# Five more weight places split ahead for the recurrence, reordered block boundaries, and pre-norm squares added on DVE

**Trace summary.** How to read it: one execution, slowest core, us unless ns; L and a number is a source line. 1 busy time by engine, 2 the same in 40 slices (tenths; PEclk the granted TensorE clock), 3 DMA queues, 4 the chain that set the end, 5 groups by cost and what they waited for, 6 DMA issues and landing times.

```text
span 1581.4 us, 23771 instructions
## 1 busy us (share of the span) xinstructions
PE 1467.2 (93%) x9888; PEld 1269.3 (80%) x9888; DVE 896.2 (57%) x1483; ACT 722.1 (46%) x1164; POOL 120.2 (8%) x141
## 2 busy tenths in 40 slices
PE   4999999999999998999999889988999979799997
PEld 2676766787877766778888889878999969799997
DVE  4455663435444535785566467775665377856642
ACT  4433332533324345545543554664444459644442
POOL 0100000000000030000000021011221010122200
PEclk9999999999999999999999899999999999899999
DMA  8433333122222261222344454434656544356651
GB/s 333 129 107 133 108 133 107 54 80 80 81 93 80 69 254 56 91 84 78 134 133 134 147 207 160 134 107 140 188 189 189 162 146 150 119 173 187 187 187 54
DMA packets 58841, 212.56 MB, mean 134 GB/s; under 512 B 6448, under 2 KB 7728, under 8 KB 58736
## 3 DMA queue, kind: packets, MB, share of 16 engines
q1 hardware_dynamic: 57408, 205.29, 39.2%
q0 software_dynamic: 1328, 5.77, 1.2%
HBM read 209.98 MB, written 1.05 MB: 133 GB/s over the span
## 4 chain that ended last, share of the span: by engine, by line
PE 79%; DVE 12%; ACT 6%; DMA 2%; issue 1%; SPq 1%; POOL 0%; ACTq 0%; DVEq 0%; POOLq 0%
PE B L650 51%; PE B L1077 7%; PE B L668 6%; DVE WL L1865 3%; PE B L794 3%; ACT WH L1274 2%; DMA RAW<-wstream 2%; PE B L1060 1%; PE B L1088 1%; PE B L874 1%; DVE M L2297 1%; PE B L680 1%; PE B L988 1%; PE B L861 1%; DVE X L2304 1%
## 5 line engine op out<-in xcount | busy, mean ns | idle before, releaser
L1865 DVE TENSOR_TENSOR WL<-RAW,WH 128x1024 fp32r<-128x1024 f32 x336 | 412.0, 1235 | 394.0 <-ACT WH L1274 393.2
L650 PE MATMUL B<-XH,WH 128*128 128x256 f32 (+1 forms) x1632 | 521.2, 319 | 7.2 <-DVE WL L1865 2.8
L650 PE MATMUL B<-XL,WH 128*128 128x256 f32 (+1 forms) x1632 | 504.1, 309 | 0.0
L650 PE MATMUL B<-XH,WL 128*128 128x256 f32 (+1 forms) x1632 | 504.0, 309 | 0.0
L1274 ACT ACTIVATE WH<-RAW 128x1024 fp32r<-128x1024 f32 x336 | 346.0, 1052 | 112.3 <-DMA RAW<-wstream 112.1
L650 PEld LDWEIGHTS B<-XH,WH 128*128 128x128 f32 x1632 | 311.0, 191 | 35.5 <-issue 11.3
L650 PEld LDWEIGHTS B<-XL,WH 128*128 128x128 f32 x1632 | 310.8, 190 | 21.7 <-issue 6.0
L650 PEld LDWEIGHTS B<-XH,WL 128*128 128x128 f32 x1632 | 310.7, 190 | 17.1
L668 PE MATMUL B<-XH,WH 128*128 128x256 f32 (+1 forms) x208 | 73.8, 355 | 32.6 <-DVE XL L2309 20.4
L1077 PE MATMUL B<-HH,WL 128*128 128x256 f32 x304 | 85.3, 280 | 0.0
L1077 PE MATMUL B<-HL,WH 128*128 128x256 f32 x304 | 85.2, 280 | 0.0
(11 more groups left out here) (317 smaller groups left out, 2427.9 us busy)
## 6 DMA issues: line engine op xcount, KB each, us to landing
RAW<-wstream SPq DMA_DIRECT2D x384, 512.0 KB, 3.6
X<-x_t SPq DMA_DIRECT2D x4, 512.0 KB, 6.8
SW<-small POOLq DMA_DIRECT2D x2, 896.0 KB, 8.9
SW<-small POOLq DMA_DIRECT2D x2, 768.0 KB, 7.7
BT<-rel POOLq DMA_DIRECT2D x1, 1024.0 KB, 15.1
X<-consts POOLq DMA_DIRECT2D x1, 768.0 KB, 8.4
out_t<-X SPq DMA_DIRECT2D x3, 256.0 KB, 2.5
BT<-rel POOLq DMA_DIRECT2D x1, 512.0 KB, 10.7
```

The source lines that it names most:

```text
L650: last = mm(out, w, x, start=i == 0, stop=i == len(pairs) - 1)
L1865: v.tensor_tensor(lo_of(h), raw_of(h), hi_of(h).bitcast(f32), ALU.subtract).then_inc(lo_ready, 1)
```

**Starting point.**

| | us |
|---|---|
| median of 3 runs | 1579.97 (1577.64 to 1580.19) |
| profiled execution | 1583.17, span 1581.4 |
| boundary, from the end of the sum's matmul to the start of the last columns' matmuls (chain): attention | 938.60 to 952.06 |
| feed-forward 0 | 1070.33 to 1083.05 |
| recurrence | 1267.91 to 1279.42 |
| feed-forward 1 | 1374.37 to 1387.09 |
| R2's root starts in the recurrence | 1287.06 |
| DVE idle before its first eviction in the recurrence | 5.19 (until 1288.01) |
| TensorE's last wait for an eviction there | 0.38 (until 1312.04) |

**Reference program.**

```
def recurrent_mixer(h, w_in, conv_w, conv_b, w_a, b_a, w_i, b_i, lam, w_out):
    proj = h @ w_in
    gate, xr = jnp.split(proj, 2, axis=-1)
    gate = jax.nn.gelu(gate, approximate=True)
    xc = lax.conv_general_dilated(xr, conv_w, ...) + conv_b      # causal, 4 taps
    xg = xc.reshape(b, s, LRU_BLOCKS, LRU_BLOCK_W)
    r = jax.nn.sigmoid(jnp.einsum('bsni,nij->bsnj', xg, w_a) + b_a).reshape(b, s, LRU_WIDTH)
    i = jax.nn.sigmoid(jnp.einsum('bsni,nij->bsnj', xg, w_i) + b_i).reshape(b, s, LRU_WIDTH)
    log_a = -LRU_C * r * jax.nn.softplus(-lam)
    a = jnp.exp(log_a)
    mult = jnp.sqrt(-jnp.expm1(2.0 * log_a))
    u = mult * (i * xc)
    _, hs = lax.associative_scan(combine, (a, u), axis=1)        # h = a * h + u
    return (hs * gate) @ w_out

def swiglu(h, w_gate, w_up, w_down):
    return (jax.nn.silu(h @ w_gate) * (h @ w_up)) @ w_down
```

**Change tried.** Five more slots (29 to 33) are opened for weight halves: three for the recurrence's first eight columns and two for the second part of the product down of feed-forward 0. While that product runs, ACT and DVE go up to five halves further ahead (`down_more`, `RG_MORE`), and in the recurrence the splits start at the half 12 instead of 6 (`RG_HI`, `RG_LO`). Since three of the slots lie on the hidden layer's work tiles, TensorE waits ahead of the fifth half of the product down until the whole hidden layer is split. At every boundary the last copy and split of the block before, and the one or two copies ahead of XH2, move behind XH2 and XL2. The squares of the new residual are added by three DVE instructions behind XL2 instead of by GpSimd, and the matmul that sums them stands in the middle of the fourth column instead of after it.

```diff
@@ -213,7 +213,9 @@
 BLOCK2 = AT["stick_qk"]
 LATE = BLOCK2 + 5
-NSLOT = 29
+
+HIDDEN, DOWN_LATE = 5, AT["down0"] + 9
+NSLOT = 34
 END, MORE = 28, 5
@@ -241,7 +243,8 @@
         return [0, 1, 2, 3, 8, 27, 28]
     if k < BLOCK2:
         return [0, 1, 2, 3, 8, 10, 17, 27, 28]
-    return [0, 1, 2, 3, 8, 9, 10] + ([11, 12] if k >= LATE else [])
+    more = [29, 30, 31] if AT["rg_x"] <= k < AT["rg_a0"] else [32, 33] if DOWN_LATE <= k < AT["rg_x"] else []
+    return [0, 1, 2, 3, 8, 9, 10] + ([11, 12] if k >= LATE else []) + more
@@ -250,6 +253,8 @@
           *((s, AT["wout", 0] + 8, AT["wout", 0] + 1) for s in range(18, 26)), (8, AT["z", 1, FIRST[0]], AT["wout", 0] + 3),
           (27, AT["merge", 1] + MORE, AT["merge", 1] + 1), (28, AT["merge", 1] + MORE, AT["merge", 1] + 1),
           (10, AT["merge", 1] + END + 3, AT["merge", 1] + 25), (17, AT["merge", 1] + END + 3, AT["merge", 1] + 25),
+          (29, AT["rg_x"], AT["down0"] + HIDDEN), (30, AT["rg_x"], AT["down0"] + HIDDEN), (31, AT["rg_x"], AT["attn_out"] + 8),
+          (32, DOWN_LATE, AT["down0"]), (33, DOWN_LATE, AT["down0"]),
           (9, BLOCK2, AT["wout", 1] + 3), (11, LATE, AT["wout", 1] + 8), (12, LATE, AT["wout", 1] + 8))
@@ -280,8 +285,14 @@
-RG_HI = (7, 8, 9, 10, 11, 13, 14, 16)
-RG_LO = (5, 5, 6, 7, 9, 11, 13, 15)
+RG_MORE = 5
+RG_HI = (11, 11, 12, 13, 14, 15, 16, 16)
+RG_LO = (11, 11, 11, 11, 11, 12, 13, 14)
+
+
+def down_more(u):
+
+    return min(5, u // 3)
 def rg_gate_of(j):
@@ -332,7 +343,7 @@
         SLOT_AT = [8 * KB_ * i for i in range(4)] + [kb(113), kb(121), kb(133), kb(141), kb(48), kb(134), kb(142), kb(16), kb(24),
                                                    kb(0), kb(8), kb(16), kb(24), kb(80),
                                                    *(kb(103 + 4 * i) for i in range(7)), kb(134), kb(138),
-                                                   kb(109), kb(125)]
+                                                   kb(109), kb(125), kb(62), kb(70), kb(126), kb(0), kb(8)]
         RAW = [sb(f"RAW{i}", a, HALF) for i, a in enumerate(SLOT_AT)]
         WL = [sb(f"WL{i}", a, HALF, dt=f32r) for i, a in enumerate(SLOT_AT)]
         WH = [sb(f"WH{i}", a + 4 * KB_, HALF, dt=f32r) for i, a in enumerate(SLOT_AT)]
@@ -476,6 +487,7 @@
         silu_ready, hraw_ready, hh_ready, hl_ready = sem("silu_ready"), sem("hraw_ready"), sem("hh_ready"), sem("hl_ready")
         msq_ready, xsq_ready, acc_ready, sum_ready = sem("msq_ready"), sem("xsq_ready"), sem("acc_ready"), sem("sum_ready")
+        xsq_added = sem("xsq_added")
         r1_ready, r2_ready, r2t_ready = sem("r1_ready"), sem("r2_ready"), sem("r2t_ready")
         mr_step, x_new, nh_ready, nl_ready = sem("mr_step"), sem("x_new"), sem("nh_ready"), sem("nl_ready")
         score_ready, w_soft, p_ready, max_ready, e_ready, a_turned, a_done, ah_ready = (
@@ -569,12 +581,6 @@
                 sum_blocks(msq_ready, SQ2, PA, PB_, blocks, lambda b: b)
                 n.next(msq_ready, KT)
-            def pre_sum():
-                pool.wait_ge(sum_ready, n.next(sum_ready))
-                sum_blocks(xsq_ready, SQ2, PA, PB_, KT, lambda b: b // 2)
-                n.next(xsq_ready, KT // 2)
-                n.next(sum_ready)
-
             def hidden(i):
                 for f in range(FB):
                     j = FB * i + f + 1
@@ -608,21 +614,16 @@
             n.next(msq_ready, KT)
             small_weights(1)
             padding(1)
-            n.next(sum_ready)
             pool.wait_ge(halves_done, AT["wout", 1] + 3)
             rel_q = rel.rearrange("p (h q) t -> p h q t", q=2)
             pool.dma_start(X[:, 0:6, CT], consts2).then_inc(bias_in, 16)
             pool.dma_start(BT[:, :, 0:P], rel_q[:, :, 0, 0:P]).then_inc(bias_in, 16)
             pool.dma_start(BT[:, :, P:TW], rel_q[:, :, 1, :]).then_inc(bias_in, 16)
             post_sum(6)
-            pre_sum()
             post_sum(6)
-            pre_sum()
             hidden(0)
             post_sum(4)
-            pre_sum()
             post_sum(6)
-            pre_sum()
             hidden(1)
             post_sum(4)
@@ -1039,16 +1040,21 @@
             def nl(kt, h=0):
                 return XL2[:, kt, :]
-            def pre_normed(k0, ring, after=4):
+            def pre_normed(k0, ring):
                 outs = [take(banks.ring(ring))[:, 0:SEQ] for _ in range(3)]
                 for kt in some_columns(k0, outs, nh, nl, range(KT)):
                     pe.wait_ge(nl_ready, n.next(nl_ready))
-                for i in range(3, after):
-                    column(k0 + i, take(banks.ring(ring))[:, 0:SEQ], nh, nl)
-                bank = take(5)
-                pe.wait_ge(acc_ready, n.next(acc_ready))
-                mm(bank[:, 0:SEQ], ones[:, 0:P], PB_[:, :], start=True, stop=True).then_inc(sum_ready, 1)
+                out, k = take(banks.ring(ring))[:, 0:SEQ], k0 + 3
+                pe.wait_ge(lo_ready, SPLITS[k])
+                for kt in range(KT):
+                    if kt == KT // 2:
+                        bank = take(5)
+                        pe.wait_ge(xsq_added, n.next(xsq_added))
+                        mm(bank[:, 0:SEQ], ones[:, 0:P], PB_[:, :], start=True, stop=True).then_inc(sum_ready, 1)
+                    for p, (w, x) in enumerate(((hi_of(k), XH2), (hi_of(k), XL2), (lo_of(k), XH2))):
+                        last = mm(out, w[:, kt * P:(kt + 1) * P], x[:, kt, :], start=kt == 0 and p == 0, stop=kt == KT - 1 and p == 2)
+                last.then_inc(halves_done, 1)
             def token_rows(k, half, outs):
@@ -1069,7 +1075,7 @@
                 outs = {}
                 for u in range(FB - TAIL):
                     pe.wait_ge(lo_ready, SPLITS[k0 + u])
-                    pe.wait_ge(hl_ready, FB * i + u + 1)
+                    pe.wait_ge(hl_ready, FB * i + (FB if u == HIDDEN - 1 else u + 1))
                     for m in range(KT):
                         if u == 0:
                             outs[m] = take(DOWN[m])
@@ -1522,7 +1528,8 @@
                     for m in range(KT):
                         act.wait_ge(halves_done, k0 + m + 1)
                         normed_block(m, where["W", 1, m][0], lambda m: GPOST[:, KT + m, 1:2])
-                        hi_upto(k0 + m + lead - 2)
+                        if m < KT - 1:
+                            hi_upto(k0 + m + lead - 2)
             def take(b):
@@ -1548,7 +1555,8 @@
                     take(b)
                     act.wait_ge(halves_done, k0 + m + 1)
                     normed_block(m, b, gain)
-                    hi_upto(k0 + m + LEAD)
+                    if m < KT - 1:
+                        hi_upto(k0 + m + LEAD)
             def next_upper(gain):
@@ -1559,10 +1567,10 @@
                     if k1 % 2 == 0:
                         A(SQ2[:, k1 - 2:k1, :], X[:, k1 - 2:k1, XT], ACT.Square).then_inc(xsq_ready, 1)
-            def boundary(gain, k_next, scale=1.0 / D):
+            def boundary(gain, k_next, scale=1.0 / D, more=0):
                 norm_root(4, R1, r1_ready, scale)
-                hi_upto(k_next + LEAD - 2)
                 next_upper(gain)
+                hi_upto(k_next + LEAD - 1 + more)
                 norm_root(5, R2, r2_ready)
             def ffn(i):
@@ -1582,7 +1590,7 @@
                 for m in range(KT):
                     take(DOWN[m])
                 for u in range(FB - TAIL):
-                    hi_upto(k0 + u + LEAD)
+                    hi_upto(k0 + u + LEAD + (down_more(u) if i == 0 else 0))
                 for m in range(KT):
                     if m < KT - 1:
                         act.wait_ge(down_ready, n.next(down_ready))
@@ -1702,11 +1710,12 @@
                         take(bank_of(m))
                     act.wait_ge(halves_done, k0 + m + 1)
                     normed_block(m, bank_of(m), lambda k: vec("mixpost", k))
-                    hi_upto(k0 + m + LEAD)
+                    if m < KT - 1:
+                        hi_upto(k0 + m + LEAD)
             def recurrence():
                 k0 = AT["rg_x"]
-                boundary(lambda k: vec("mixpre", KT + k), k0)
+                boundary(lambda k: vec("mixpre", KT + k), k0, more=RG_MORE)
                 def upper_conv(j):
                     act.wait_ge(conv_ready, j + 1)
@@ -2279,7 +2288,7 @@
                         dve.wait_ge(mr_step, c + 1)
                         v.tensor_tensor(X[:, r, :], X[:, r, :], M0[:, r, :], ALU.add).then_inc(x_mid, 1)
                 else:
-                    lo_upto(k0 + KT - 1 + lead - 2)
+                    lo_upto(k0 + KT - 2 + lead - 2)
             def take(b):
@@ -2317,13 +2326,17 @@
                         lower_parts(c - 1)
                 if gain:
                     lower_parts(last)
+                    wait(xsq_ready, KT // 2)
+                    link(v.tensor_tensor(SQ2[:, 0:4, :], SQ2[:, 0:4, :], SQ2[:, 4:8, :], ALU.add))
+                    link(v.tensor_tensor(SQ2[:, 0:2, :], SQ2[:, 0:2, :], SQ2[:, 2:4, :], ALU.add))
```

(16 more changed lines are left out.)

**After the run.** Run time went down by 1.1%.

With the change the kernel takes 1564.44 us (median of four, 1561.74 to 1566.72) against 1580.08 us (four, 1577.64 to 1580.69): ratio 0.9894, 95% interval 0.9874 to 0.9915. The profiled executions have spans of 1561.3 and 1581.4 us.

A forecast was written before the change was run, and what follows sets the result against it. TensorE was taken to wait for others at the block boundaries and in the recurrence, where DVE is busy. Boundaries 6.8 us plus recurrence 8 us make 14.8 us, less 1 us for new waits: 1566 us, between 1561 and 1572.

The forecast's parts named there:

- Boundaries: copies and splits out of the chain, 6.8 us: At the four block boundaries: weight copies and splits leave the chain of waits, saving 2.6 + 1.8 + 0.6 + 1.8 = 6.8 us.
- DVE's own chain stays, at 10.9 us: At each boundary: DVE's chain of additions and lower halves was taken to remain, at 10.9 us.
- The squares' additions fall into DVE's idle time, R2 comes 1.4 us earlier, nothing else: Before the second root: additions fall into 5.19 us of DVE idling; the root comes 1.4 us earlier, its matmul half a column earlier.
- Recurrence: 8 us, from splits that DVE makes ahead and the earlier root: In the recurrence: TensorE's holes of 2.75, 3.32 and 0.38 us and 2.8 us of lower clock go; 8 us should last.
- 1.3 us for banks that DVE frees late: In the recurrence: 1.3 us taken off the 9.2 us gain, for banks that DVE frees late.
- 1 us for new waits: Over the whole sum: 1 us taken off the 14.8 us gain for new waits.
- The way to the other side, transfers that land late: Before the second root: ACT waits for late transfers, boundaries' gain lost, recurrence starts 5 us later, 1585 us; slower had chance 0.03.

**Why the time was right, and one of its parts was not.**

The main cause of the measured outcome, 15.79 us less between the first block's boundary and the last sum: TensorE waits less for DVE, through three parts of the change. Taking the squares' additions off GpSimd is the largest: put back there alone, they cost 6.97 us, and made on DVE alone in the kernel before they save 5.39 us. Putting the old order at the boundaries back costs 3.90 us, of which 3.05 us are later first columns; taking the weights split ahead away costs 3.71 us, 4.71 us of it in the recurrence, less 1.10 us in columns that ran longer at the higher clock. The rows of the changed kernel tell the same: the first columns start 3.65 us sooner in sum over four boundaries (order), the three first columns are 4.89 us shorter (their waits of 5.34 us for lower halves are gone), and the recurrence is 7.31 us shorter behind them, of which some 1.3 us is the earlier second root.

- *The time, 1566 us, and the direction.* Right: 1564.44 us was measured. The sum was 6.8 us for the boundaries, 8 us for the recurrence, less 1 us. The recurrence came out as forecast. That the boundaries' 6.8 us came so near to the 8.54 us that were measured is luck: the term counted 3.5 us that were not there, and an effect that was not seen put some 5 us in their place.
- *Boundaries: copies and splits out of the chain, 6.8 us.* They did leave the chain. But the 6.8 us are four lengths of 13.5, 12.7, 11.5 and 12.7 us less 10.9 us each, and only the 11.5 us starts at the end of the sum's matmul. The others start at 938.60, 1070.33 and 1374.37 us, where the product ends and the sum's matmul has not begun. In the kernel before the sum's matmuls are

```profile
939.04 0.70 PE L713 MATMUL B<-SQ,C 128*128 128x256 f32 x2 [0.47 <-ACT SQ L1534]
1070.80 0.70 PE L713 MATMUL B<-SQ,C 128*128 128x256 f32 x2 [0.47 <-ACT SQ L1534]
1267.20 0.70 PE L713 MATMUL B<-SQ,C 128*128 128x256 f32 x2 [0.47 <-ACT SQ L1534]
1374.82 0.70 PE L713 MATMUL B<-SQ,C 128*128 128x256 f32 x2 [0.47 <-ACT SQ L1534]
```

  From their ends the four lengths are 12.3, 11.5, 11.5 and 11.6 us, and less 10.9 us that is 3.3 us in all, near the 3.90 us that the old order alone cost.
- *DVE's own chain stays, at 10.9 us.* This step failed. With the new order and the squares still on GpSimd the chain was 10.8 us at three of the boundaries, so its length had been read rightly, but off a kernel in which two additions of GpSimd run beside it. In the kernel before, a pair of lower halves takes 1.92 us beside GpSimd's 1.28 us and a product of 128x512 takes 1.76 us beside its 1.37 us; without GpSimd they take 0.88 and 0.69 us, while the same product at the chunks ahead of it took 0.68 us in both kernels. DVE's chain was thus 2.1 us too long at each boundary. Order and squares together bring DVE's last lower half 12.2 us sooner over the four boundaries, and shorten the way from the sum to the end of the three columns by 3.65 + 4.89 = 8.54 us; the rest is lost because there TensorE itself is now the slower one.
- *The squares' additions fall into DVE's idle time, R2 comes 1.4 us earlier, nothing else.* The first half was right: 1.22, 0.69 and 0.43 us on DVE end well ahead of the sum's matmul. With the squares back on GpSimd the recurrence behind the columns was 1.34 us longer, as the earlier root would give. What failed is that the move was priced only by that: that kernel's three columns were also 5.69 us longer. The later place of its sum cannot be the reason, as it stands behind these columns. That it is GpSimd running beside DVE was shown by two additions on GpSimd whose result nobody reads: DVE's instructions grew by 1.50 us a boundary, 6.0 us in all, and the three columns by 2.93 us. The other 3.1 us TensorE had in hand, as it takes the columns in part at 1.2 GHz: the columns' end then follows DVE's last lower half by 3.2 to 3.4 us instead of 3.5 to 4.4 us.
- *How GpSimd delays DVE.* The rows fit an instruction that waits, not one that runs slowly: GpSimd's second addition ended at 1277.69 us, and the product that DVE had to do ended 0.55 us later, near its undisturbed 0.69 us (1276.48 + 1.76 = 1278.24). The Trainium skill, page "SBUF — State Buffer", states in the section "Who interferes with whom" that a DVE instruction with two SBUF inputs contends with a GpSimd instruction that reads SBUF, and in the section "SBUF: two separate sides" that whichever of the two starts first gets the shared ports for its whole length. The traces agree, also on the order: with the idle additions the product that started 0.11 us ahead of GpSimd kept its 0.68 us, and the addition behind it took 1.41 us.
- *Recurrence: 8 us, from splits that DVE makes ahead and the earlier root.* Right, in mechanism and size. The four splits ahead of the convolution's fourth lower half are gone, the first gate product starts 0.4 us behind the columns' last matmul, and from the three columns to the gates' end the recurrence is 8.3 us shorter. (DVE was busy for 4.93 us only in the last three of its first five windows of 5 us, in the first two for 2.54 and 4.54.) DVE as the engine that held TensorE was right as well: with ACT's copies made ahead and DVE's splits left between the taps, the recurrence lost 6.95 of its 7.31 us. The places alone are worth less than the whole: without them, and everything else of the change kept, 4.71 us of the recurrence came back. The rest fits the earlier root (1.34 us) and one more split made at the boundary: the hole ahead of the seventh column did not come back, only the one ahead of the first gate product (3.31 us) and one of 1.83 us for an eviction in the second.
- *1.3 us for banks that DVE frees late.* Right in kind: 0.87 us of TensorE's wait for the eviction of a column is left.
- *1 us for new waits.* About that was lost, but elsewhere: from the gates' last matmul to the recurrence's last sum it takes 48.11 us instead of 47.08 us. 0.3 us of it is a longer wait of TensorE for the gated result (4.4 us, before 4.1). The rest goes with the clock, and some matmuls behind are a little sooner: 80 matmuls of the output product behind that wait took 11.6 us at a granted clock of 0.80, before 10.6 us at 0.88. The kernel without the places shows 47.23 us there and the kernel before with the squares moved alone 47.85 us, so it is not the places that decide it; what does was not shown.
- *The way to the other side, transfers that land late.* It did not happen on the path. ACT does wait for transfers in the recurrence after the change, by 0.34, 1.01, 1.38 and 0.37 us, but TensorE's only wait up to the gates' end is the 0.87 us for DVE. DMA went from 0.56 to 0.65 busy during the product down, and TensorE did not stop.

**What to carry to other kernels.**

Where DVE holds a chain, look at what GpSimd does beside it before taking the chain's length as given: compare the same instruction at moments with and without GpSimd, since a group's mean hides it, and move GpSimd's reading work out of those microseconds, even onto DVE if it has idle time right behind. Work that two engines do ahead for a third (copies on ACT, splits on DVE) belongs behind the last thing that the third waits for, not in front of it. Take lengths that are to be compared from the same event: three of the four boundaries were measured from 1.2 us further ahead than the fourth, and that alone made 3.5 us of a forecast of 14.8. Price such parts together: the earlier second root and the one split already out of the way took away part of the hole that the splits made ahead were to fill.

**What the hardware showed that was not expected.**

An addition of 128x512 on GpSimd (1.28 to 1.38 us) cost the two-input DVE instructions beside it 1.04 to 1.07 us, on a chain in which it had no part. And TensorE's clock was at 1.2 GHz for 15 to 23 us of the four boundaries' 41 to 48 us of columns in every kernel, with or without waits inside them. Time at the lower clock and waits stand in for each other there: with idle additions on GpSimd only 0.88 us showed as waits and 4.55 us more as time at 1.2 GHz, and yet the columns ended where DVE's last lower half put them. So when that lower half came told more here than the waits did, and both told more than the medians.
